# Turning the hidden rows of a mixture of experts by a matmul that adds both halves, and a new order of steps

### What is the reference?

```python
def swiglu(xb, wg, wu, wd):
    return (jax.nn.silu(xb @ wg) * (xb @ wu)) @ wd      # 1024 -> 512 -> 1024, fp32

def expert_block(args):
    xb, e = args
    return swiglu(xb, lp['w_eg'][e], lp['w_eu'][e], lp['w_ed'][e])

yb = lax.map(expert_block, (xin, block_e)).reshape(n_rows, d)
return jax.ops.segment_sum(yb[dest] * sw[:, None].astype(h.dtype), st, num_segments=t)
```

### Which lines change?

The turn of an expert no longer transposes gate and up into a bank each, with two VectorE reductions that add the halves. It multiplies each 128x128 block by `twice`, two 64x64 identities on top of each other, so that the sum of the two halves comes out of TensorE, gate and up side by side in bank 1. ScalarE's silu and VectorE's product read that bank directly. The step order changes: the scatter of the expert before comes ahead of the turn, and the gather and the select come behind it, ahead of the down projection. The select moves from bank 3 to bank 0, the down projection begins with its second half, and the new selection matrices of a group are made behind the select.

```diff
-        self.iot, self.wsum = A.get(130), A.get(32)
+        self.iot, self.twice, self.wsum = A.get(130), A.get(64), A.get(32)
         self.GU, self.sg, self.HT = A.get(2, 512), A.get(4, 64), A.get(4, 64)
-        self.sums = [A.get(4, 64) for _ in range(2)]
...
             yield "gate", e
             yield "up", e
+        if e:
+            yield "scatter", e - 1
+        if e < 32:
+            yield "turn", e
             if e < 28:
                 yield "gather", e + 4
             yield "select", e
-            yield "turn", e
-        if e:
-            yield "scatter", e - 1
-        if e < 32:
             yield "down", e
...
-            b = bank(3, "select", e)
+            b = bank(0, "select", e)
...
         elif what == "turn":
+            T.wait_ge(*act.of("gate", e))
+            T.wait_ge(*dve.of("up", e))
+            b = bank(1, "turn", e)
             for gu in range(2):
-                T.wait_ge(*(dve.of("up", e) if gu else act.of("gate", e)))
-                T.turn(bank(gu, "turn", e, gu), [(o.GU[:, gu, 128 * k:128 * k + 128], 128 * k) for k in range(4)]
-                       ).then_inc(*pe("turn", e, gu))
+                for k in range(4):
+                    m = T.mm(b[:, 256 * gu + 64 * k:256 * gu + 64 * k + 64], o.GU[:, gu, 128 * k:128 * k + 128],
+                             o.twice, True, True)
+            m.then_inc(*pe("turn", e))
         elif what == "down":
             T.wait_ge(*dve.of("hid", e))
             bs = [bank(2 + half, "ye", e, half) for half in range(2)]
...
-                for half in range(2):
+                for half in (1, 0) if s == 0 else (0, 1):
...
         elif what == "turn":
-            S.wait_ge(*dve.of("sums", e, 0))
+            S.wait_ge(*pe.of("turn", e))
             if e:
                 S.wait_ge(*dve.of("hid", e - 1))
-            S.act(o.sg, o.sums[0], ACT.Silu).then_inc(*act("silu", e))
+            S.act(o.sg, K.ps("turn", e)[:, 0:256].rearrange("p (k c) -> p k c", k=4), ACT.Silu).then_inc(*act("silu", e))
...
+    V.tt(o.twice, K.ident[:, 0:64], K.ident[:, 64:128], ADD).then_inc(*dve())
...
         elif what == "turn":
-            if e:
-                V.wait_ge(*act.of("silu", e - 1))
-            for gu in range(2):
-                V.wait_ge(*pe.of("turn", e, gu))
-                V.red(o.sums[gu].unsqueeze(3), K.ps("turn", e, gu)[:, :].rearrange("p (k h c) -> p k c h", k=4, h=2),
-                      ADD).then_inc(*dve("sums", e, gu))
-                K.free(dve, "turn", e, gu)
-            V.wait_ge(*dve.last)
             V.wait_ge(*act.of("silu", e))
             if e:
                 V.wait_ge(*pe.of("ye", e - 1, 1))
-            V.tt(o.HT, o.sg, o.sums[1], MUL).then_inc(*dve("hid", e))
-            if e % 4 == 3 and e < 24:
-                selected(e // 4 + 2)
+            V.tt(o.HT, o.sg, K.ps("turn", e)[:, 256:512].rearrange("p (k c) -> p k c", k=4),
+                 MUL).then_inc(*dve("hid", e))
+            K.free(dve, "turn", e)
...
             K.free(dve, "select", e)
+            if e % 4 == 3 and e < 24:
+                selected(e // 4 + 2)
```

More of the change, by code:

```diff
@@ L2109, in __init__ @@
         self.identr = K.sb("identrf", [128, 32], F32R, ctx)
-        NAR = 2210
+        NAR = 1762
         A = Arena(K.sb("ar_few", [128, NAR], F32, ctx), NAR)
-        self.iot, self.wsum = A.get(130), A.get(32)
+        self.iot, self.twice, self.wsum = A.get(130), A.get(64), A.get(32)
         self.iotar, self.iotah = self.iot[:, 0:64], self.iot[:, 129:130]
         self.GU, self.sg, self.HT = A.get(2, 512), A.get(4, 64), A.get(4, 64)
-        self.sums = [A.get(4, 64) for _ in range(2)]
         x = K.AHF[:, :].rearrange("p (i k n) -> p i k n", i=2, k=8)
@@ L2270, in few_act @@
             if e:
-                S.wait_ge(*pe.of("turn", e - 1, 0))
+                S.wait_ge(*pe.of("turn", e - 1))
             S.act(o.by_rows(0), K.ps("gate", e)[:, :].rearrange("r (p k) -> r p k", k=4),
@@ L2322, in few_dve @@
             if e:
-                V.wait_ge(*pe.of("turn", e - 1, 1))
+                V.wait_ge(*pe.of("turn", e - 1))
             V.cp(o.by_rows(1), K.ps("up", e)[:, :].rearrange("r (p k) -> r p k", k=4)).then_inc(*dve("up", e))
```

### What does the profiler show before the change?

How to read it: one execution, slowest core, us unless ns; L and a number is a source line. 1 busy time by engine, 2 the same in 40 slices (tenths; PEclk the granted TensorE clock), 3 DMA queues, 4 the chain that set the end, 5 groups by cost and what they waited for, 6 DMA issues and landing times.

```text
span 3050.7 us, 40463 instructions
## 1 busy us (share of the span) xinstructions
PE 2878.3 (94%) x17446; PEld 2173.4 (71%) x17446; DVE 1361.4 (45%) x1976; ACT 1056.1 (35%) x1500; POOL 228.5 (7%) x261
## 2 busy tenths in 40 slices
PE   7999999899999989999889889999999999998998
PEld 4854689645555458888667457888878888786998
DVE  4766545533333353333474345333353333435554
ACT  4533444322222242222454224222242222435543
POOL 0025460200000000000020000000000000200000
PEclk8999899899999989999999999999999999999999
DMA  6468756499999933332252542232322323321453
GB/s 247 138 221 331 242 152 180 167 398 421 421 421 421 421 133 95 99 102 78 94 208 85 184 169 80 83 111 87 94 83 90 108 86 95 135 96 40 134 187 97
DMA packets 330190, 536.30 MB, mean 176 GB/s; under 512 B 14324, under 2 KB 291732, under 8 KB 294036
## 3 DMA queue, kind: packets, MB, share of 16 engines
q1 hardware_dynamic: 330004, 533.63, 49.2%
HBM read 532.54 MB, written 1.05 MB: 175 GB/s over the span
## 4 chain that ended last, share of the span: by engine, by line
PE 86%; DVE 6%; ACT 3%; DMA 3%; issue 1%; SPq 1%; POOL 0%; DVEq 0%; ACTq 0%; POOLq 0%
PE ps L186 82%; PE ps L185 2%; PE ps L192 2%; DVE LR L241 2%; DVE ar L241 1%; ACT HR L311 1%; ACT ar L311 1%; DMA RAW<-in_ada_w 1%; SPq L346 1%; DVE X L241 1%; DMA RAW<-in_ewi 1%; DVE ar L251 1%; DMA RAW<-in_w_in 1%; DVE AL L241 0%; DVE X L251 0%
## 5 line engine op out<-in xcount | busy, mean ns | idle before, releaser
L186 PE MATMUL ps<-AH,HR 128*128 128x512 f32 (+1 forms) x2488 | 877.2, 353 | 39.1 <-DVE AL L241 22.1
L186 PE MATMUL ps<-AL,HR 128*128 128x512 f32 (+1 forms) x2488 | 869.9, 350 | 0.0
L186 PE MATMUL ps<-AH,LR 128*128 128x512 f32 (+1 forms) x2488 | 868.7, 349 | 0.0
L241 DVE TENSOR_TENSOR LR<-RAW,HR 128x2048 fp32r<-128x2048 f32 (+3 forms) x232 | 487.1, 2101 | 565.5 <-ACT HR L311 555.4
L311 ACT ACTIVATE HR<-RAW 128x2048 fp32r<-128x2048 f32 (+3 forms) x232 | 404.2, 1744 | 613.7 <-PE ps L186 578.4
L186 PEld LDWEIGHTS ps<-AH,HR 128*128 128x128 f32 x2488 | 479.4, 193 | 109.5 <-ACT ar L311 14.9
L186 PEld LDWEIGHTS ps<-AH,LR 128*128 128x128 f32 x2488 | 479.1, 193 | 59.0
L186 PEld LDWEIGHTS ps<-AL,HR 128*128 128x128 f32 x2488 | 479.7, 193 | 57.8
L241 POOL TENSOR_TENSOR ar<-ar 128x384 f32<-128x384 f32 (+7 forms) x124 | 138.6, 1124 | 1242.6 <-DMA ar<-in_cst 1020.1
L186 PE MATMUL ps<-ar 64*64 64x64 f32 (+8 forms) x1270 | 160.2, 333 | 34.4 <-DVE ar L241 18.9
L251 DVE SCALAR_TENSOR_TENSOR X<-ps,mod,X 128x256 f32<-128x256 f32 x152 | 67.4, 480 | 234.5 <-PE ps L186 234.5
(11 more groups left out here) (218 smaller groups left out, 3502.0 us busy)
## 6 DMA issues: line engine op xcount, KB each, us to landing
RAW<-in_ada_w SPq DMA_DIRECT2D x72, 1024.0 KB, 6.6
RAW<-in_f1i SPq DMA_DIRECT2D x44, 1024.0 KB, 5.0
RAW<-in_f2i SPq DMA_DIRECT2D x44, 1024.0 KB, 5.0
RAW<-in_w_in SPq DMA_DIRECT2D x32, 1024.0 KB, 5.4
RAW<-in_w_eu SPq DMA_DIRECT2D x17, 1024.0 KB, 14.2
HF<-in_w_ed SPq DMA_DIRECT2D x17, 1024.0 KB, 14.5
LF<-in_w_eu SPq DMA_DIRECT2D x17, 1024.0 KB, 15.1
RAW<-in_w_ada SPq DMA_DIRECT2D x16, 1024.0 KB, 6.8
```

The lines of the kernel that those rows point to most:

```text
L186: return self.e.matmul(o, w, x, start=start, stop=stop)
L241: return self.e.tensor_tensor(o, a, b, op) if self.e else NOTHING
```

### What were the times without the change?

| | before |
|---|---|
| median of 3 runs (lowest to highest) | 3052.78 us (3049.76 to 3065.14) |
| profiled execution: time, span | 3052.78 us, 3050.7 us |
| TensorE busy over the span | 2878.3 us (94%) |
| VectorE, ScalarE busy over the span | 1361.4 us (45%), 1056.1 us (35%) |
| 640 to 1040 us, in each 40 us: TensorE busy, granted clock | 40.00 us, 1.00 |
| 640 to 1040 us: bytes moved, busy share of the DMA engines | 420 to 423 GB/s, 1.01 to 1.02 |
| weight loads, issue to landing, 640 to 680 us | 8.2 to 12.1 us |
| weight loads, issue to landing, 980 to 1020 us | 15.5 to 19.1 us |
| reductions of the turned banks on VectorE, 128x512 | 0.68 us each, 2 for each expert |

### Faster or slower?

The kernel now needs 1.4% more time.

| | before | after |
|---|---|---|
| median (lowest to highest), 4 runs each, same chip | 3055.92 us (3049.76 to 3065.14) | 3100.0 us (3092.75 to 3109.32) |
| ratio, 95% interval | | 1.0143 [1.0121, 1.0164] |
| span of the profiled execution | 3050.7 us | 3095.6 us |
| VectorE busy over the span | 1361.4 us | 1321.7 us |
| TensorE instructions | 17446 | 17702 |

A forecast was written before the change was run, and what follows sets the result against it. TensorE was taken to pace the expert loop; 32 x 0.84 us for the turn plus 28 x 0.55 us of waiting made 42 us, taken as 40 us: 3092 us, range 3064 to 3108 us, slower at 0.81.

The forecast's parts named there:

- TensorE sets the pace there: Loop over 32 experts: waits run unbroken through TensorE's matmuls, scatters 14.69 us apart; removed VectorE work mostly off this path.
- The weights are no new limit: Expert loop: no matmul waits for the 421 GB/s loads, so a slower TensorE meets no new limit; gains capped some 10 us.
- The turn costs 0.84 us more: Each expert's turn: eight transposes, 0.95 us, become 16 fp32 passes of 0.112 us, 1.79 us; 32 x 0.84 us.
- The strongest rival: Turn: short passes stream at half 0.119 us, copy half hidden; about 8 us left, 3061 us; same 0.14, faster 0.05.
- The wait for the gather's copy: Ahead of the down projection: bank 2 is held until ScalarE copies the gather; 0.55 us standing still in 28 experts.
- the reversed halves: Down projection: starting with its second half doesn't help, as both banks are waited for first.
- The small terms: Last four experts: no gather covers silu and product, which adds a little; an exposed copy is lost.

### Why was the prediction right?

**The main cause.** TensorE paces the loop over the experts, and the change gave it more to do and a new wait. The loop grew by 42.1 us of the 44.9 us by which the profiled execution grew: an expert took 16.09 us in place of 14.69 us. About 0.85 us of that is the turn, which went from eight fp32 transposes (0.85 us until the next step began) to eight fp32 matmuls of two passes each (a pass is one instruction of TensorE; 1.70 us), and 0.50 us is a wait ahead of the down projection for ScalarE's copy of the gathered columns out of the same PSUM bank. With that wait taken away the loop lost 15.4 of the 42.1 us and stayed 26.7 us longer than before. The prediction was 3092 us, 40 us above a median of 3052.78 us; 3100.0 us were measured, 44.1 us above a median of 3055.92 us, a ratio of 1.0143 [1.0121, 1.0164]. So 3 of the 8 us between them are the kernel before.

**TensorE sets the pace there: held.** Before, the loop's matmuls stood in an unbroken chain. VectorE lost 40 us of reductions over the whole program, and that bought nothing: with the new turn alone, in the old order, the kernel took 3096.25 us, 1.0119 [1.0091, 1.0147] of the time before.

**The weights are no new limit: held.** With TensorE slower, the loads moved 400 GB/s in place of 421 GB/s, and landed 7 to 11 us after their issue in place of 15.5 to 19.1 us: the backlog that had been growing went away. The same rows suggest that even a faster TensorE could have gained little here; no run tried that.

**The turn costs 0.84 us more: the difference held, by two errors that cancel.** The new turn was put at 16 passes of 0.112 us, from seven fp32 weight loads that took 1.57 us at a granted clock of 0.50; it took 1.70 us until the next step began, not 1.79 us. The old turn was put at 0.95 us, 0.119 us a transpose, which is its piece in the chain of waits; its scatter began after 0.85 us, so a transpose stood for 0.106 us. Both stretches run to the end of their last instruction, though the next one had started while that one ran, and so both terms were 0.1 us too large: that their difference came out right owes something to luck. From the second on, the seven loads started 0.214 us apart, which at twice the clock would have given 16 x 0.107 = 1.71 us. The strongest rival, that a pass with 64 columns streams in half the time of a transpose's 128, was wrong: with 128 columns in every turn matmul but the last the turn still took 1.70 us and the kernel 3099.49 us. So a pass with a full 128x128 fp32 weight tile cost the same with 64 moving columns as with 128. The Trainium skill, on the page "TensorE: Matmul & The Clock Gate", in the section on LDWEIGHTS, has a weight load take its columns divided by 1.2, in nanoseconds, an estimate of 107 ns for 128 columns. At a granted clock of 1.00 the mean of 0.106 us a pass agrees with it, and the 0.112 us between starts inside a turn lies 5% above. At a granted clock of 0.50 such loads started 0.214 us apart, twice that, and there the measurement decides. No run changed the load alone, so that it is the load that paces the passes is not shown.

**The wait for the gather's copy: held, in size and cause.** The gather brings in the columns of a later expert and holds bank 2 until ScalarE has copied them; before, the turn and the scatter stood between it and the down projection, which writes bank 2 next. The wait was put at 0.55 us from the trace before; 0.50 us was measured. Letting the down projection wait for each bank only when it first writes into it, so that it starts in the free one, took the gap away: 15.52 us for an expert, 3079.67 us in all. The same kernel shows that the reversed halves of the changed kernel don't help as they stand, since both banks are waited for ahead of the first matmul.

**The small terms.** The last four experts, with no gather left to cover the silu and the product, took 15.28 us in place of some 14.17 us, 1.1 us more where 0.84 us had been counted with "a little" on top. The prediction's sum of 42 us was then taken as 40 us, because VectorE's copy of up, which TensorE waits for in the last four experts of the kernel before, would be hidden; the loop's 42.1 us says that the sum was nearer. The other 3 us of the profiled span lie outside the loop's read-outs, 0.8 us ahead of them and 2.0 us behind. The part behind them, the same program in every kernel here, took 1957.9 to 1963.1 us in six profiled executions, so 2.0 us of it say nothing of the change.

**What the parts cost alone.** The order by itself, with the old transposes and reductions, took 1.0059 [1.0037, 1.0082] of the time before, 16.1 us in the loop: TensorE stood still for 0.50 us ahead of the down projection there too, and started 0.10 us after the copy out of the bank had ended. That copy began when the gather was through, 0.24 us after the silu. The new turn by itself, in the old order, took 36.4 us in the loop. The two parts alone sum to 52.5 us and together cost 42.1 us, so they are not quite additive; some 4 us of that is a lower clock that only the kernel with the new turn in the old order showed in its last experts.

### What carries over to other kernels?

Work taken off an engine that doesn't set the pace is worth nothing where the engine that does gets it; count what the pacing engine receives, in passes: an fp32 matmul stood for two here, each with its own weight load and 0.106 us on average for a 128x128 tile with 64 or 128 moving columns, while an fp32 transpose stood for one. When steps are reordered, go through what each bank's next user waits for: a step that stood between a read-out and the bank's next writer was cover, and moving it lays the read-out bare. Waiting for two banks ahead of a loop waits for the slower of them, whatever order the loop then uses them in; here waiting for each bank at its first use gave back 0.57 us for each expert.

### What did the runs show of the hardware that was not expected?

With the new turn in the old order, the scatters between the last experts, three in a row, fell to a granted clock of 0.50, the 1.2 GHz level: a scatter took 3.33 us on the chain where it took 1.97 us an expert before, though the 16 short passes ahead of it still ran at 1.00. Ahead of each of these turns TensorE had stood still for 0.8 us, and then ran 16 passes of 64 columns. The scatter one expert ahead of these had the same gap and the same turn before it and kept 1.00, and in the kernel after the last scatters kept it too, so the gap alone doesn't decide it. What does was not tried.
